# Sample rows of four heads in column strips and state updates in pairs of row strips, in a retention stage

**Profile.** The page is one execution under the profiler, slowest core; times in us unless marked ns, Lnnn a source line. Parts: engine busy times, 40 slices in busy tenths (PEclk is TensorE's granted clock), DMA queues, the critical chain, the costliest instruction groups (busy, mean ns, idle before and its releaser), DMA issues. The chain is left out here.

```text
span 1486.5 us, 26479 instructions
## 1 busy us (share of the span) xinstructions
PE 1441.7 (97%) x9549; PEld 1234.3 (83%) x9549; DVE 789.9 (53%) x1427; ACT 600.2 (40%) x1337; POOL 384.8 (26%) x520
## 2 busy tenths in 40 slices
PE   6999999999999999989999999999999999999997
PEld 6987877666776767768879999999999999788886
DVE  5422200053434444451268466766676666699967
ACT  6430111121435444541244445444544455444444
POOL 2236531040013424212003443434343332000000
PEclk9999999997999999999999999999999999999999
DMA  7421223251524434333321333233223335856864
GB/s 265 148 99 50 103 102 133 89 171 29 170 62 122 131 84 126 90 80 116 105 106 37 107 114 110 79 108 113 78 79 111 113 100 183 290 190 200 266 196 174
DMA packets 143359, 186.82 MB, mean 126 GB/s; under 512 B 22947, under 2 KB 89812, under 8 KB 143078
## 3 DMA queue, kind: packets, MB, share of 16 engines
q1 hardware_dynamic: 138462, 175.72, 36.8%
q0 software_dynamic: 4800, 9.84, 2.4%
HBM read 149.25 MB, written 36.19 MB: 125 GB/s over the span
## 5 line engine op out<-in xcount | busy, mean ns | idle before, releaser
L2993 PE MATMUL p_ff<-s_ff_th,s_ff_rhi 128*128 128x266 f32 x640 | 183.1, 286 | 0.6 <-ACT s_ff_u L2575 0.6
L2995 PE MATMUL p_ff<-s_ff_tl,s_ff_rhi 128*128 128x266 f32 x640 | 183.1, 286 | 0.0
L2996 PE MATMUL p_ff<-s_ff_th,s_ff_rlo 128*128 128x266 f32 x640 | 183.0, 286 | 0.0
L2993 PE MATMUL p_ff<-s_xh,s_ff_rhi 128*128 128x266 f32 x608 | 176.2, 290 | 3.5 <-DVE s_ff_rlo L2763 2.7
L2995 PE MATMUL p_ff<-s_xl,s_ff_rhi 128*128 128x266 f32 x608 | 175.3, 288 | 0.0
L2996 PE MATMUL p_ff<-s_xh,s_ff_rlo 128*128 128x266 f32 x608 | 175.2, 288 | 0.0
L118 PE MATMUL p_ip<-s_ip_hi,s_xh 128*128 128x512 f32 (+2 forms) x400 | 149.4, 374 | 2.8 <-DVE s_xl L216 2.8
L120 PE MATMUL p_ip<-s_ip_hi,s_xl 128*128 128x512 f32 (+2 forms) x400 | 148.4, 371 | 0.0
L119 PE MATMUL p_ip<-s_ip_lo,s_xh 128*128 128x512 f32 (+2 forms) x400 | 148.2, 371 | 0.0
L2993 PEld LDWEIGHTS p_ff<-s_xh,s_ff_rhi 128*128 128x128 f32 x608 | 116.4, 191 | 12.3 <-DVE s_ff_rlo L2763 7.6
L3098 PE MATMUL p_ff<-s_fd_wh,s_fd_ah 128*128 128x512 f32 x308 | 121.0, 393 | 0.9 <-DVE s_fd_wl L2871 0.9
(11 more groups left out here) (321 smaller groups left out, 3068.1 us busy)
## 6 DMA issues: line engine op xcount, KB each, us to landing
s_ff_raw<-in_w_up SPq DMA_DIRECT2D x44, 512.0 KB, 4.7
s_fd_lanes<-in_w_down SPq DMA_DIRECT2D x77, 256.0 KB, 3.5
s_fd_lanes<-a_rows SPq DMA_DIRECT2D x66, 256.0 KB, 3.7
a_rows<-s_ff_cv SPq DMA_DIRECT2D x22, 512.0 KB, 2.8
s_ff_scr<-in_w_down SPq DMA_DIRECT2D x11, 1024.0 KB, 5.9
s_pages<-in_cache_kv_latent SPq DMA_DIRECT2D x68, 128.0 KB, 2.2
s_ip_raw<-in_w_in SPq DMA_DIRECT2D x4, 2048.0 KB, 9.2
s_pages<-in_cache_kv_latent POOLq DMA_DIRECT2D x60, 128.0 KB, 2.5
```

Of the source, the lines that this page charges most:

```text
L2993: pe.matmul(out, rhi[:, s, ks_], hi_cols(k), start=first and k == 0, stop=False, skip_group_check=True)
L2995: pe.matmul(out, rhi[:, s, ks_], lo_cols(k), start=False, stop=False, skip_group_check=True)
L2996: mm = pe.matmul(out, rlo[:, s, ks_], hi_cols(k), start=False, stop=last and k == 3, skip_group_check=True)
```

**Starting point.**

| | before |
|---|---|
| median of three runs | 1491.24 us |
| profiled execution, its own time | 1488.22 us |
| its span | 1486.5 us |
| TensorE matmul (PE) busy | 1441.7 us, 97% |
| VectorE (DVE) busy | 789.9 us, 53% |
| ScalarE (ACT) busy | 600.2 us, 40% |
| GpSimd (POOL) busy | 384.8 us, 26% |
| mean granted TensorE clock | 0.986 |

**Task.**

```python
def retention_chunk(state, q, k, v, log_gamma):
    ...
    scores = jnp.einsum('blhd,bmhd->bhlm', qf, kf) * decay[None]
    inner = jnp.einsum('bhlm,bmhe->blhe', scores, vf)
    q_dec = qf * jnp.exp((n + 1.0)[:, None] * log_gamma[None, :])[None, :, :, None]
    cross = jnp.einsum('blhd,bhde->blhe', q_dec, state)
    k_dec = kf * jnp.exp((L - 1.0 - n)[:, None] * log_gamma[None, :])[None, :, :, None]
    new_state = jnp.exp(L * log_gamma)[None, :, None, None] * state + jnp.einsum('blhd,blhe->bhde', k_dec, vf)
    return new_state, inner + cross
```

**Change tried.** The 32 sample rows of head h now stand in output partitions 32h to 32h+31, in columns 0 to 127 of `out_b`, and the learned tokens' rows in columns 128 to 255; products of four heads follow each other in four column strips of TensorE (`first_out`). Gate rows, sample keys and sample values are loaded a second time in that order by 16 small transfers; norm, gate, back turn and the high and low parts of chunk 0 read it. The state products take the keys and values of head h from partitions 32h on, two heads in two row strips and two banks (`own_pair`). Eight projections (`EARLY`) move to chunk 0: one ahead of the last rope transpose, seven between the pairs. The rest stand two in a chunk, one in chunk 1, three in chunk 8. The new sample states are stored in two halves, ahead of the load of chunk 3, and not in one transfer behind the load of chunk 4. The copies to `q_own` become two instructions, the masked values two.

```diff
-        items_at = {(j, place): 1 for j in range(1, NT) for place in range(3)}
...
+        PAIRS, EARLY = OWN // 2, 8
+        items_at = {(-1, 0): 1, (0, 1): EARLY - 1}
+        items_at.update({(j, place): 1 for j in range(1, NT) for place in range(2) if (j, place) != (1, 0)})
+        items_at[NT - 1, 2] = 1
...
         def own_bank(i):
-            return proj_b[:, (NT + i) % 2, :]
+            return back_b[:, 0, :] if i % 2 else proj_b[:, 0, :]
 
         def item_bank(n):
-            return proj_b[:, (NT + OWN + n) % 2, :]
+            return state_b if n < EARLY and n % 2 else proj_b[:, 1 if n < EARLY else n % 2, :]
+
+        def own_part_of(i):
+
+            pair, second = divmod(i, 2)
+            return 2 * (pair % 2) + second, pair // 2
...
+        def chunk_in(j):
+            return 64 * (j // NC + 1) + (112 if j % NC == 0 else 0)
...
+                for h in range(H):
+                    cols, at = slice(h * DK, (h + 1) * DK), slice(h * NS, (h + 1) * NS)
+                    for s, r0 in enumerate((0, T0 - NS)):
+                        sp.dma_start(chunk[0][at, 3, s * DK:(s + 1) * DK], spill["g"][r0:r0 + NS, cols]
+                                     ).then_inc(z_loaded[0], 16)
+                    sp.dma_start(v_strips[at, :], spill["v"][0:NS, cols]).then_inc(R["own_in"], 16)
+                    sp.dma_start(k_strips[at, :], spill["k"][0:NS, cols]).then_inc(R["own_in"], 16)
+                for half in range(2):
+                    sp.wait_ge(R["own_set"], (half + 1) * OWN // 2)
+                    sp.dma_start(state_out_s[4 * half:4 * half + 4].rearrange("b h d e -> d b h e"),
+                                 s_old[:, 4 * half:4 * half + 4]).then_inc(R["old_stored"], 16)
                 for j in range(NC, NT):
                     sp.wait_ge(R["gated"], j - NC + 1)
                     sp.wait_ge(R["out_done"], j - NC + 1)
-                    if j == NC:
-                        sp.wait_ge(R["own_done"], OWN)
                     load_chunk(j)
-                    if j == NC + 1:
-                        sp.wait_ge(R["own_set"], OWN)
-                        sp.dma_start(state_out_s.rearrange("b h d e -> d b h e"), s_old[:]
-                                     ).then_inc(R["old_stored"], 16)
...
+                pool.wait_ge(R["own_in"], 16 * (2 * H + 1))
+                for b4 in range(2):
+                    batches = own_batch[:, 4 * b4:4 * b4 + 4]
+                    pool.tensor_tensor(v_own[b4][:], v_strips[:].unsqueeze(1).to_broadcast([P, 4, DK]),
+                                       batches.unsqueeze(2).to_broadcast([P, 4, DK]), ALU.mult
+                                       ).then_inc(R["v_own"], 1)
...
+                def own_pair(pair):
+                    if pair == 0:
+                        pe.wait_ge(S["proj_out"], NT)
+                        pe.wait_ge(S["r_out"], NT)
+                    pe.wait_ge(R["v_own"], pair // 2 + 1)
+                    for i in (2 * pair, 2 * pair + 1):
+                        h, b4 = own_part_of(i)
+                        at = slice(h * NS, (h + 1) * NS)
+                        if pair:
                             pe.wait_ge(R["own_set"], i - 1)
-                        pe.matmul(own_bank(i), chunk[0][0:NS, 1, h * DK:(h + 1) * DK],
-                                  v_own[:, 4 * b4:4 * b4 + 4, h, :], start=True, stop=True
-                                  ).then_inc(R["own_done"], 1)
+                        pe.matmul(own_bank(i), k_strips[at, :], v_own[b4][at], start=True, stop=True,
+                                  skip_group_check=True, tile_position=(h * NS, 0)).then_inc(R["own_done"], 1)
+
+                def first_out():
+
+                    for s, c0 in ((1, T0 - NS), (0, 0)):
+                        for h in range(H):
+                            m = pe.matmul(out_b[h * NS:(h + 1) * NS, 0, s * DK:(s + 1) * DK],
+                                          pt[0:T0, 0, h, c0:c0 + NS], chunk[0][0:T0, 2, h * DK:(h + 1) * DK],
+                                          start=True, stop=s == 1, skip_group_check=True, tile_position=(0, h * NS))
+                    for b in range(DEC_B):
+                        for h in range(H):
+                            m = pe.matmul(out_b[h * NS:(h + 1) * NS, 0, 0:DK], q_own[:, h, b, :], s_old[:, b, h, :],
+                                          start=False, stop=b == DEC_B - 1, skip_group_check=True,
+                                          tile_position=(0, h * NS))
+                    return m
...
                 chunk_turn(0)
+                for i in items_of(-1, 0):
+                    project(i)
                 rturn_part(NT - 1)
...
+                    if j == 0:
+                        for pair in range(PAIRS):
+                            own_pair(pair)
+                            for i in items_of(0, 1)[2 * pair:2 * pair + 2]:
+                                project(i)
+                    for i in items_of(j, 1) if j else ():
+                        project(i)
```

More of the change, by code:

```diff
@@ L652, in latent_retention @@
         qf = kit.sb(c, "rt_qf", [P, 2, H, P])
-        v_own = kn[0:NS].rearrange("p h t -> p (h t)")[:, 0:DEC_B * H * DK].rearrange(
-            "p (b h d) -> p b h d", b=DEC_B, h=H)
+        v_own = [own_rest[b4].take(f"rt_v_own{b4}", [P, 4, DK]) for b4 in range(2)]
+        k_strips, v_strips = (own_rest[2].take("rt_" + n, [P, DK]) for n in ("k_strips", "v_strips"))
         s_old = mh_rest.take("rt_s_old", [P, DEC_B, H, DK])
-        own_batch = kit.sb(c, "rt_own_batch", [NS, DEC_B])
+        own_batch = kit.sb(c, "rt_own_batch", [P, DEC_B])
         eps = kit.sb(c, "rt_eps", [P, 1])
@@ L680, in latent_retention @@
         items = [("k", h, p) for h in range(H) for p in COLS] + [("q", h, p) for h in range(H) for p in COLS]
-        own_at = {(0, 1): 4, (0, 2): 4}
-        items_at = {(j, place): 1 for j in range(1, NT) for place in range(3)}
[L683 to L687, removed]
+        PAIRS, EARLY = OWN // 2, 8
+        items_at = {(-1, 0): 1, (0, 1): EARLY - 1}
+        items_at.update({(j, place): 1 for j in range(1, NT) for place in range(2) if (j, place) != (1, 0)})
+        items_at[NT - 1, 2] = 1
+        assert sum(items_at.values()) == len(items)
         def items_of(j, place):
@@ L705, in load_chunk @@
                 def load_chunk(j):
-                    for i, nm in enumerate(names):
+                    for i, nm in enumerate(names if j else names[0:3]):
                         sp.dma_start(chunk[j % NC][0:rows(j), i, :], spill[nm][col0(j):col0(j) + rows(j), :]
@@ L803, in norm_part @@
                         act.wait_ge(R["summed"], j)
-                    for h in range(H):
+                    n, parts = (n, H) if j else (P, 2)
+                    for h in range(parts):
                         m = act.activation(sq[0:n, h, :], out_b[0:n, 0, h * DK:(h + 1) * DK], ACT.Square,
@@ L878, in q_own_part @@
                     dve.wait_ge(R["q_zero"], 1)
[L879 to L884, removed]
+                    flat, last = q_own[:].rearrange("p h b t -> p h (b t)"), NS - DEC_T
+                    own = flat[:, :, 0:DEC_B * NS - DEC_T].rearrange("p h (b s) -> p h b s", s=NS + DEC_T)
+                    dve.tensor_copy(own[:, :, :, 0:DEC_T],
+                                    qf[:, 0, :, 0:last].rearrange("p h (b t) -> p h b t", t=DEC_T))
+                    dve.tensor_copy(flat[:, :, DEC_B * NS - DEC_T:], qf[:, 0, :, last:NS]).then_inc(R["q_own"], 1)
                 def keep_part(j):
@@ L915, in gate_part @@
                 def gate_part(j):
-                    n = rows(j)
+                    n, parts = (P, H) if j else (P, 2)
                     dve.wait_ge(R["rooted"], j + 1)
-                    dve.reciprocal(rs[0:n, j, :], sd[0:n, j, :]).then_inc(R["inverted"], 1)
+                    dve.reciprocal(rs[0:n, j, 0:parts], sd[0:n, j, 0:parts]).then_inc(R["inverted"], 1)
                     if j >= 2:
@@ L921, in gate_part @@
                     dve.wait_ge(R["inverted"], j + 1)
-                    dve.tensor_tensor(og[0:n, j % 2], heads(out_b[0:n, 0, :]),
-                                      rs[0:n, j, :].unsqueeze(2).to_broadcast([n, H, DK]), ALU.mult
+                    gated = og[0:n, j % 2, 0:parts]
+                    dve.tensor_tensor(gated, heads(out_b[0:n, 0, :])[:, 0:parts],
+                                      rs[0:n, j, 0:parts].unsqueeze(2).to_broadcast([n, parts, DK]), ALU.mult
                                       ).then_inc(R["scaled"], 1)
                     dve.wait_ge(R["scaled"], j + 1)
-                    dve.tensor_tensor(og[0:n, j % 2], og[0:n, j % 2], heads(chunk[j % NC][0:n, 3, :]), ALU.mult
+                    dve.tensor_tensor(gated, gated, heads(chunk[j % NC][0:n, 3, :])[:, 0:parts], ALU.mult
                                       ).then_inc(R["gated"], 1)
@@ L931, in lo_part @@
                     dve.wait_ge(R["hi_out"], j + 1)
+                    if j == 0:
```

(65 more changed lines are left out.)

37 lines of the change are left out of this document (18 added, 19 removed).

**Predicted.** It took TensorE's own order of products to bound the retention stage: 21.4 us on the path minus 3.5 minus 4.5, plus 1.4, less 2.5 for clock and waits, is 12.3 us net, so 1479 us, range 1470 to 1486.

**After the run.** Faster: a run takes 0.96% less time than it did.

The changed kernel takes 1475.37 us, the median of six runs (1471.9 to 1477.24); the kernel before took 1487.06 us beside it (six runs, 1482.37 to 1491.3). The ratio is 0.9904, with a 95% interval of 0.9881 to 0.9928. The profiled execution took 1476.62 us, its span is 1474.8 us, against 1486.5 us before, and the mean granted clock of the span rose from 0.986 to 0.989.

What follows compares the result with a forecast made beforehand.

Steps and rivals of the forecast that it cites:

- The sample rows: Chunk 0 of the retention stage: four heads abreast in the sample rows take 10.8 us to about 3.5.
- The updates: State updates of chunk 0, two abreast: 7.5 us one by one, 3.8 two abreast, taken as 4.5 us.
- the later loop: Loop behind chunk 0: eight projections of 1.37 us leave it about 11 us shorter, while seven add 9.6 us in chunk 0.
- The deduction for the clock: 2.5 us taken off the gain for a clock still reduced in the sparse products and for new waits.
- The rival of the prediction: Later loop cannot outrun chunk loads issued 9.67 us apart; kernel ends near 1489 us; chance 0.15 for within 0.5%.
- run under the denser work: State stores, moved ahead of the load of chunk 3, run under denser work; no size given.

**Why the prediction was right, and where its terms were not.**

**The main cause.** The prediction forecast 1479 us, 12.3 us less than the 1491.24 us known then; beside the changed kernel the median fell by 11.7 us, from 1487.06 to 1475.37 us, a ratio of 0.9904 (0.9881 to 0.9928). The cause is that chunk 0 of the retention stage became dense on TensorE: four heads' sample products run abreast in strips of 32 columns, the state updates two by two in strips of 32 rows, and eight key projections stand between and ahead of them. In the profiled executions the stage, from the first turn of chunk 0 to the first product of attention, fell from 109.7 to 90.0 us, in two ways of about equal size. About 9.9 us of the 19.7 are the clock: TensorE's granted clock had a mean of 0.91 in the stage before, which is 19.7 us at the lower of its two levels, and 1.00 after. The other half is work done abreast, in pauses or in a cheaper layout. With the strips put back in turn the 64 sample passes took 5.9 instead of 1.9 us; with both updates of a pair in one strip the four pairs took 3.4 us more; the projection ahead of the rope transpose cut a pause from 1.67 to 0.18 us. These are 8.9 us. Some 2.4 us more are the new layout of the sample rows, read from the traces and not tried alone: with strips in turn their block takes 5.9 us against 10.8 before, and the clock of 0.77 there explains 2.5 of these 4.9 us. Together these parts are 21.2 us, 1.5 more than the 19.7; 0.7 of that went to a longer wait for a chunk, and the rest is not resolved. With strips, pairs and early projections all undone the kernel was no faster than before (ratio 1.0019, 1.0004 to 1.0035). At the end of the kernel the clock counts for less than in the stage, because attention lost clock: by the means of the whole span, 0.986 and 0.989, it is some 4.6 of the 11.7 us, and the rest is the work.

**The sample rows: right kind, sized too small.** The prediction took 10.8 us to 3.5; they took 1.9. It had no row for strips abreast and left room. With the products head after head in the same strips a pass took 0.092 us, abreast 0.029, a factor of 3.1 for four strips. The Trainium skill, "TensorEngine Tiling (Array Packing)", Theoretical Speedup, gives up to 4 times for a dimension of at most 32; the trace stays below that, at 3.1 for the columns, and at 1.8 for two row strips (1.90 to 1.06 us a pair).

**The updates and the later loop: right, in part by offsets.** Predicted were 4.5 us for the four pairs and about 11 us less in the later loop. Four pairs of 1.06 us are 4.2 us, and from the first scores of chunk 1 to attention it is 68.7 us instead of 80.1, 11.3 less. But the prediction priced a projection by the length of its row, 1.37 us, which overlaps the next; from start to start one takes 1.2 to 1.3 us, so eight gave back about 10 us. The clock gave another 2 us, since before it was low in the scores of chunk 1 (2.08 us, 1.05 after) and in the projection behind them; a longer wait for a chunk took 0.7 us back.

**The deduction for the clock: wrong sign.** The prediction took off 2.5 us for "a clock still reduced in the sparse products and for new waits". A new wait there was, 1.3 us for chunk 3, where the kernel before waited 0.6 us for a chunk in all. But the clock did not stay reduced; it was at full speed through the whole stage. Part of that stood in the forecast without being named: the old updates, 10.68 us at a clock of 0.66, were set against new ones priced at full clock, and at full clock the same products one by one take 7.6 us (four pairs of 1.90 us in one strip). For the products ahead of the sample rows it had no term, and there the clock gave 2.2 us: from the first turn of chunk 0 to the first sample pass it is 6.02 us instead of 8.25. With the same strips and pairs but all projections back in the later chunks, the traced execution had a mean clock of 0.88 in the stage, up to 12.3 us lost, and a stage 12.1 us longer; the waits that projections had filled were 1.6 us for VectorE, at that clock, and 1.4 us in the pause. So the early projections could be worth more than their own order: the granted clock fell, in that kernel, after a pause of 1.58 us with eight passes of 48 rows on either side of it. It does not always do so. Of ten executions of that kernel four lay at 1478.05 to 1480.48 us, with mean clocks of 0.986 to 0.990, and six at 1484.17 to 1486.85 us, with 0.982 to 0.985; and with strips and pairs undone as well, the traced execution passed the same pause at full clock and lost it in the updates. What decides between the two is open. The Trainium skill, "TensorE: Matmul & The Clock Gate", Part 1, says that the clock has two levels and that an identical kernel can meet it differently from run to run; the durations here, which go from 1.09 to 1.95 us for the same turn, and the spread of the ten executions agree.

**What made the total right all the same.** The stage gained 7.4 us more than the 12.3 forecast for the kernel: 2.2 ahead of the sample rows, 1.6 in them, 0.8 in the updates with their projections, 0.3 in the later loop, and the 2.5 that were taken off. About as much was lost outside: 5.7 us in attention, 1.2 ahead of the stage and 1.2 behind it. The prediction had no such term, and that the two amounts cancel is luck. In attention the same instructions ran with the clock at its lower level for longer: its mean was 0.91 before and 0.74 after in the first 20 us, 3.4 us lost, and 0.91 before and 0.83 after at 220 to 260 us from its start, 3.2 us lost. The idle 2.05 us between the phases are not the reason for the first fall: with 1.3 us of products put into them the clock fell in the same product and attention still took 346.9 us. What makes attention lose it for longer when the stage is short is open.

**The rival of the prediction: not met.** It held that the later loop could go no faster than its chunk loads, which were issued 9.67 us apart, and that the kernel would end near 1489 us. The first loads of chunks 3 and 4 are now 6.41 us apart (353.11 and 359.52), and TensorE waits for a chunk once, for 1.3 us. The neglected term lies beside it: the prediction said that the state stores "run under the denser work". They do so at a small price. With the store put back behind the load of chunk 4, as before, the waits come to 0.6 us instead of 1.3, and the stage is 0.4 us shorter, which the times are too coarse to show; with both halves issued only after all eight updates, and each pair of these in one strip, the wait for chunk 3 was 3.6 us and the clock fell behind it.

**What to carry to other kernels.**

Where small products stand in a row, count the granted clock of the stretch as a term of its own, in both directions: half of this stage's gain came from it, and more than half of that was given back to it in the next phase. Wide products that must run anyway are worth trying as fillers between narrow ones: here they covered waits, and with them the clock stayed full, which it did not do in every execution without them. Measure what strips abreast are worth against the same passes in turn in the same strips (5.9 against 1.9 us here), and not against the kernel before, whose passes also had another clock and another layout. Price a product by its distance to the next start, not by the length of its row. A transfer moved ahead of a load that feeds the loop should be priced as a wait of that loop.

**What the runs showed of the hardware that was not expected.**

- The clock can fall while TensorE shows as busy: in attention's first 3 us it was busy 2.83 of 3.00 us, and the clock went from full to half 2.0 us in, with 2.05 us of idle time ahead and with 0.76 us alike.
- Passes with 32 output rows are not equally dear in every layout: at full clock the old order, accumulating into rows 0 to 31, took 0.117 us for each of its last sixteen passes, and the same passes in turn in four column strips 0.092 us. Why was not tried.
- Two products of 512 columns in two row strips and two banks start 0.01 us apart and cost 1.06 us together, 1.90 us in one strip.
